# A Fourier stage whose token sums cover k = 0 to 256, with convolution taps moved into the attention

**Trace summary.** The page is one execution under the profiler, slowest core; times in us unless marked ns, Lnnn a source line. Parts: engine busy times, 40 slices in busy tenths (PEclk is TensorE's granted clock), DMA queues, the critical chain, the costliest instruction groups (busy, mean ns, idle before and its releaser), DMA issues.

```text
span 768.4 us, 8177 instructions
## 1 busy us (share of the span) xinstructions
PE 627.4 (82%) x3194; PEld 485.0 (63%) x3194; DVE 525.4 (68%) x666; ACT 332.8 (43%) x433; POOL 144.5 (19%) x91
## 2 busy tenths in 40 slices
PE   1779999999899969999599999931999999996300
PEld 0269679998665546555378888821788887875200
DVE  2571789999997776764734240498799888885197
ACT  4042223312113434556427030371488877784232
POOL 0010000029950000000031333001122211110362
PEclk9979999999999959999799999975899999999755
DMA  7945569844020300000411600099599999993352
GB/s 303 397 184 191 207 218 394 302 157 168 1 78 1 109 1 1 1 0 1 163 57 23 234 1 1 0 345 370 197 362 420 420 418 420 421 406 137 126 202 110
DMA packets 44942, 144.96 MB, mean 189 GB/s; under 512 B 7264, under 2 KB 16068, under 8 KB 37480
## 3 DMA queue, kind: packets, MB, share of 16 engines
q1 hardware_dynamic: 34568, 114.15, 38.9%
q0 software_dynamic: 5472, 20.45, 7.0%
q10 hardware_dynamic: 4864, 9.84, 3.3%
HBM read 124.34 MB, written 20.09 MB: 188 GB/s over the span
## 4 chain that ended last, share of the span: by engine, by line
PE 49%; DVE 24%; DMA 14%; ACT 7%; issue 3%; POOL 1%; ACTq 1%; SPq 0%; DVEq 0%; POOLq 0%
PE ps L547 8%; PE ps L548 8%; PE ps L549 8%; DMA m_raw<-in_moe_w_gate_dram 7%; DVE cy L1384 4%; PE ps L614 4%; DMA raw<-in_w_ada_dram 4%; PE ps L693 3%; DVE gu_lo L1750 2%; PE ps L819 2%; PE ps L822 2%; PE ps L821 2%; DMA h_rows<-h2k 2%; DVE w_lo L1342 2%; DVE dn L1519 2%
## 5 line engine op out<-in xcount | busy, mean ns | idle before, releaser
L1384 DVE SCALAR_TENSOR_TENSOR cy<-cu,tapw,cy 128x655 f32<-128x655 f32 x120 | 113.9, 949 | 3.6
L1750 DVE TENSOR_TENSOR gu_lo<-m_raw,gu_hi 128x2048 fp32r<-128x2048 f32 x34 | 77.6, 2290 | 16.5 <-ACT gu_hi L1119 15.8
L1119 ACT ACTIVATE gu_hi<-m_raw 128x2048 fp32r<-128x2048 f32 x34 | 65.0, 1916 | 18.1 <-DMA m_raw<-in_moe_w_gate_dram 16.0
L1270 POOL TENSOR_TENSOR w_lo<-raw,w_hi 128x2048 fp32r<-128x2048 f32 x7 | 32.3, 4608 | 189.4 <-ACT w_hi L1051 189.4
L547 PE MATMUL ps<-w_hi,mix 128*128 128x512 f32 x160 | 64.0, 400 | 4.3 <-DVE mix L1533 4.3
L548 PE MATMUL ps<-w_lo,mix 128*128 128x512 f32 x160 | 63.5, 397 | 0.0
L569 PE MATMUL ps<-hT,w_hi 128*128 128x320 f32 x192 | 59.9, 320 | 4.2 <-DVE hT L1365 4.2
L549 PE MATMUL ps<-w_hi,mix 128*128 128x512 f32 x160 | 63.3, 396 | 0.0
L821 PEld LDWEIGHTS ps<-gu_lo,xt_h 128*128 128x128 f32 x272 | 52.1, 192 | 11.7
L819 PE MATMUL ps<-gu_hi,xt_h 128*128 128x512 f32 x136 | 56.1, 413 | 3.8 <-DVE gu_lo L1750 3.7
L570 PE MATMUL ps<-hT,w_hi 128*128 128x320 f32 x192 | 58.8, 314 | 0.0
(11 more groups left out here) (324 smaller groups left out, 1418.5 us busy)
## 6 DMA issues: line engine op xcount, KB each, us to landing
raw<-in_w_ada_dram SPq DMA_DIRECT2D x24, 1024.0 KB, 8.3
m_raw<-in_moe_w_gate_dram SPq DMA_DIRECT2D x17, 1024.0 KB, 10.5
m_raw<-in_moe_w_up_dram SPq DMA_DIRECT2D x17, 1024.0 KB
m_raw<-in_moe_w_down_dram SPq DMA_DIRECT2D x17, 1024.0 KB, 15.7
raw<-in_w_in_dram SPq DMA_DIRECT2D x11, 1024.0 KB, 8.5
y_rows<-ys ACTq DMA_DIRECT2D x17, 512.0 KB
raw<-in_w_out_dram SPq DMA_DIRECT2D x8, 1024.0 KB, 5.5
y_rows<-pool_u POOLq DMA_DIRECT2D x1, 5120.0 KB, 26.7
```

Of the source, the lines that this page charges most:

```text
L1119: act.activation(gu_hi[q][:, :, u * FF:(u + 1) * FF], m_raw[3 * s + u][:, :].rearrange("p (k n) -> p k n", k=KB), ACT.Copy).then_inc((g_hi ...
L1384: ins = dve.scalar_tensor_tensor(out=cy[:, blk, :], in0=cu[:, blk, i:i + CY], scalar=w, in1=cy[:, blk, :], op0=MUL, op1=ADD)
L1750: dve.tensor_tensor(gu_lo[s][u][:, :, :], m_raw[3 * s + u][:, :].rearrange("p (k n) -> p k n", k=KB), gu_hi[q][:, :, u * FF:(u + 1) * FF]. ...
```

**Old kernel.**

| what | before |
|---|---|
| median of 3 runs | 771.64 us (771.18 to 773.87) |
| profiled execution, its own time | 770.2 us |
| its span | 768.4 us |
| TensorE busy (share of the span) | 627.4 us (82%) |
| VectorE busy | 525.4 us (68%) |
| ScalarE busy | 332.8 us (43%) |
| GpSimd busy | 144.5 us (19%) |
| mean granted clock of TensorE | 0.916 |
| chain that ended last | PE 49%, DVE 24%, DMA 14%, ACT 7% |
| `cy` steps of the convolution (L1384) | 120 on DVE, 113.9 us, 949 ns each |

**Reference program.**

```python
def fourier_mix(u):
    uh = u.reshape(B, L, FOURIER_HEADS, FOURIER_HEAD_CH).astype(jnp.float32)
    f = jnp.fft.fftn(uh, axes=(1, 3), norm='ortho').real
    return f.reshape(B, L, FOURIER_CH).astype(u.dtype)
...
y = lax.conv_general_dilated(u, w[:, None, :], ...)   # 31 taps, one filter per channel, 512 channels
```

**Modification.** A real sequence has a transform whose second half mirrors the first. The token sums are now made for k = 0 to 256 for the cosines and k = 1 to 255 for the sines; both lie in one 512 column table, loaded in one transfer where there were two. ScalarE writes each head's `fpq` in five copies where it wrote two: the two halves computed, the context part of both tables, and the mirrored halves, read in reverse, for the sines with scale -1. The two columns in which the sine sum is zero are set once by VectorE. The key splits, which ScalarE did one after each of its copies, are done two at a time. In the Fourier stage VectorE does 8 convolution steps where it did 26; the other 18 follow at the end of the attention units, three at each, as the loop there already does while steps are left. The pairs of PSUM banks that the Fourier products and the pooling products write are assigned anew, and what they wait for with them.

```diff
-N_DFT = 2
+HN = N_LAT // 2 + 1
...
-    PM_PAIR = (2, 0, 1, 3)
+    FM_PAIR = (0, 2, 1, 0)
+    PM_PAIR = (2, 1, 0, 3)
...
@@ TensorE
-        for n in range(8):
-            h, part = n // 2, n % 2
-            if n >= 3:
-                pe.wait_ge(fpq_made, n - 2)
-            out = pair((1 + n) % 3)
+        for h in range(4):
+            if h == 3:
+                pe.wait_ge(fpq_made, 1)
+            out = pair((1 + h) % 3, D).rearrange("p (a n) -> p a n", a=2)
             for t in range(LT):
-                half = raw[raw_count(STREAM.index(("dft", t // 2)))[0]][:, t % 2 * 1024 + part * 512:t % 2 * 1024 + (part + 1) * 512]
-                pe.matmul(out[:, 0:N_LAT], fu[:, t, h * P:(h + 1) * P], half, start=(t == 0), stop=(t == LT - 1))
-            pe.matmul(out[:, N_LAT:TOK], fu[:, LT, h * P:(h + 1) * P], cst[:, C_DPR + part * P:C_DPR + (part + 1) * P],
-                      start=True, stop=True).then_inc(fpq_ps, 1)
-            if n == 0:
+                chans = fu[:, t, h * P:(h + 1) * P]
+                pe.matmul(out[:, 0, 0:HN], chans, table[:, t, 0:HN], start=(t == 0), stop=(t == LT - 1))
+                pe.matmul(out[:, 1, 0:HN - 2], chans, table[:, t, HN:N_LAT], start=(t == 0), stop=(t == LT - 1))
+            for part in range(2):
+                mm = pe.matmul(out[:, part, HN:HN + P], fu[:, LT, h * P:(h + 1) * P], cst[:, C_DPR + part * P:C_DPR + (part + 1) * P], start=True, stop=True)
+            mm.then_inc(fpq_ps, 1)
+            if h == 0:
...
-            if n >= 2:
-                keys_T(n - 2)
+            else:
+                keys_T(2 * h - 2)
+                keys_T(2 * h - 1)
         for h in range(4):
-            pe.wait_ge(fpq_made, min(6 + h, 8))
+            pe.wait_ge(fpq_made, (3, 3, 4, 4)[h])
             if h == 3:
                 pe.wait_ge(fm_lo, 1)
-            out = pair(h % 3)
+            out = pair(FM_PAIR[h])
...
         for g in range(4):
-            if g < 2:
-                pe.wait_ge(fm_lo, g + 3)
-            elif g == 3:
+            if g < 3:
+                pe.wait_ge(fm_lo, g + 2)
+            else:
                 pe.wait_ge(kT_made, 6)
...
@@ ScalarE
-        for n in range(8):
-            act.wait_ge(fpq_ps, n + 1)
-            act.activation(fpq[:, n // 2, n % 2, :], pair((1 + n) % 3), ACT.Copy).then_inc(fpq_made, 1)
-            if n < 6:
...
-            if n >= 3:
-                keys_out(n - 3)
+        def spectrum(h):
+
+            act.wait_ge(fpq_ps, h + 1)
+            got = pair((1 + h) % 3, D).rearrange("p (a n) -> p a n", a=2)
+            act.activation(fpq[:, h, 0, 0:HN], got[:, 0, 0:HN], ACT.Copy)
+            act.activation(fpq[:, h, 1, 1:HN - 1], got[:, 1, 0:HN - 2], ACT.Copy)
+            act.activation(fpq[:, h, 0, HN:N_LAT], got[:, 0, HN - 2:0:-1], ACT.Copy)
+            act.activation(fpq[:, h, :, N_LAT:TOK], got[:, :, HN:HN + P], ACT.Copy)
+            act.activation(fpq[:, h, 1, HN:N_LAT], got[:, 1, HN - 3::-1], ACT.Copy, scale=-1.0).then_inc(fpq_made, 1)
+
+        key_high(0)
+        key_high(1)
+        spectrum(0)
+        for h in range(1, 4):
+            spectrum(h)
+            if h < 3:
+                key_high(2 * h)
+                key_high(2 * h + 1)
+            if h < 3:
+                keys_out(2 * h - 2)
+                keys_out(2 * h - 1)
+        keys_out(4)
         keys_out(5)
...
@@ VectorE
-        ins.then_inc(arow_step, 1)
+        link(ins)
+        dve.memset(fpq[:, :, 1, 0:HN:HN - 1], 0.0).then_inc(arow_step, 1)
...
             ins.then_inc(klo_made, 1)
-            conv(3)
-        conv(8)
+            conv(1)
+        conv(2)
...
@@ constants
-    dft = np.concatenate([np.cos(th) * scale, np.sin(th) * scale], axis=1).astype(np.float32)
+    dft = np.concatenate([np.cos(th[:, 0:HN]) * scale, np.sin(th[:, 1:HN - 1]) * scale], axis=1).astype(np.float32)
```

More of the change, by code:

```diff
@@ L74, in build @@
         STREAM.append(("w_in", j))
-    STREAM += [("dft", n) for n in range(N_DFT)]
-    WO_SLOT = [raw_of % NRAW for raw_of in (STREAM.index(("w_in", N_WIN - 2)), STREAM.index(("dft", 0)), STREAM.index(("dft", 1)), STREAM.index(("w_in", N_WIN - 1)))]
+    STREAM += [("dft", 0)]
+    WO_SLOT = [raw_of % NRAW for raw_of in (STREAM.index(("w_in", N_WIN - 2)), STREAM.index(("dft", 0)), STREAM.index(("ada", N_ADA - 1)), STREAM.index(("w_in", N_WIN - 1)))]
     ATT_SLOT = WO_SLOT[3]
@@ L392, in slot_free @@
             else:
-                sp.wait_ge(fpq_ps, 8)
+                sp.wait_ge(fpq_ps, 4)
         def w_out_chunk(i):
@@ L413, in _ @@
             else:
-                chunk(n, dft_d.rearrange("(t p) n -> p t n", p=P)[:, 2 * i:2 * i + 2, :], 2)
+                chunk(n, dft_d.rearrange("(t p) n -> p t n", p=P), LT)
         sp.wait_ge(qk_made, 1)
@@ L592, in over_channels @@
             return mm
-        for n in range(N_DFT):
-            wait_raw(pe, "dft", n)
+        table = wait_raw(pe, "dft", 0)[:, :].rearrange("p (t n) -> p t n", t=LT)
         def keys_T(kt):
@@ L947, in _, with key_high @@
         act.wait_ge(kB_set, 1)
-        for n in range(8):
-            act.wait_ge(fpq_ps, n + 1)
-            act.activation(fpq[:, n // 2, n % 2, :], pair((1 + n) % 3), ACT.Copy).then_inc(fpq_made, 1)
-            if n < 6:
[L952 to L956, removed]
-            if n >= 3:
-                keys_out(n - 3)
+        def key_high(kt):
+            ksrc = ck[:, :] if kt == 0 else qkv[:, kt - 1, 512:640]
+            if kt >= 2:
+                act.wait_ge(kT_ps, kt - 1)
+            act.activation(ks[kt % 2][:, 0, :, :, :], ksrc.rearrange("p (j d) -> p j d", j=KV).unsqueeze(2).broadcast_to([P, KV, 2, HD]),
+                           ACT.Copy).then_inc(khi_made, 1)
+        def spectrum(h):
[18 more added lines that the diff above has]
+        keys_out(4)
         keys_out(5)
@@ L1007, in _ @@
             act.wait_ge(fm_ps, h + 1)
-            act.activation(mix1[:, 4 + h, 0, :], pair(h % 3), ACT.Copy).then_inc(fm_hi, 1)
+            act.activation(mix1[:, 4 + h, 0, :], pair(FM_PAIR[h]), ACT.Copy).then_inc(fm_hi, 1)
             if h < 3:
@@ L1262, in _ @@
         pool.wait_ge(kB_set, 1)
-        pool.wait_ge(fpq_ps, 8)
+        pool.wait_ge(fpq_ps, 4)
         pool.memset(v1[:, :, :, 1, :], 1.0).then_inc(kB_set, 1)
@@ L1536, in _ @@
             dve.wait_ge(fm_hi, h + 1)
-            dve.tensor_tensor(mix1[:, 4 + h, 1, :], pair(h % 3), mix1[:, 4 + h, 0, :].bitcast(f32), SUB).then_inc(fm_lo, 1)
+            dve.tensor_tensor(mix1[:, 4 + h, 1, :], pair(FM_PAIR[h]), mix1[:, 4 + h, 0, :].bitcast(f32), SUB).then_inc(fm_lo, 1)
             if h < 3:
```

**Effect.** Run time went down by 1.7%.

The changed kernel takes 758.83 us (median of 4 runs, 757.55 to 760.77) against 771.41 us (median of 4) for the kernel before: a ratio of 0.9829, 95% interval 0.9801 to 0.9858, so 11 to 15 us (1.4 to 2.0%) less. The forecast was 758.3 us.

A forecast was written before the change was run, and what follows sets the result against it. The prediction took TensorE to bound the kernel in the Fourier stage, along its token sums. Its terms, -13.8 - 1 + 1.5 = -13.3 us, made 758.3 us, with a range of 753.5 to 765.0.

The forecast's parts named there:

- the 13.8 us: Fourier stage token sums on TensorE: halved columns save 3.44 us per head, 13.8 us over four heads, if ScalarE keeps up.
- ScalarE keeps up: Fourier stage: ScalarE needs about 4.5 us per head, five copies taking 2.0, against TensorE's 3.9 and 0.9; just fits.
- The bank order: Pooling products: they can start without waiting for the last Fourier split, which gives perhaps 1 us more.
- The attention: Attention units: VectorE's free time takes 16.2 us of moved steps; score tiles waiting for its maxima cost 1.5 us.
- The sum: Whole kernel: -13.8 for the token sums, -1 for the banks, +1.5 for the attention, in all -13.3 us.

**Why the prediction was right.**

**The main cause.** TensorE makes half the columns in the token sums, and nothing else in the stage takes its place. From the first sum to the products over channels the time fell from 32.84 to 19.23 us, 13.6 us, against the 13.8 us that the prediction had from four times the duration of one 512 column sum (3.44 us). With the sums made twice over in the changed kernel, so that TensorE has its old columns and all else stays, that stretch took 33.06 us and the whole kernel 772.17 us, 0.9998 of the kernel before (0.9981 to 1.0014): the whole gain is gone. In the trace a product of 257 columns takes 0.43 us and one of 512 takes 0.86, at a granted clock of 1.00. At 2.4 GHz that is four cycles for each column. Just ahead of the sums, at the same clock, the input projection's products of 512 columns, whose operands are split into high and low parts (fp32r), take 0.23 us each, about one cycle for each column. The Trainium skill, "FP8 and Floating Point Precision", section "TensorE Precision Notes", says that true FP32 makes four passes through the array; the trace agrees, with 0.86 us against 0.23.

**The step that the prediction left out.** It took the moved convolution steps for a price only, and asked whether ScalarE would keep up with the shorter stage, but not VectorE. The profile before answers that: VectorE was busy 24.59 us in 29.90 us of the stage, and TensorE was to need 19. With the 18 steps put back into the Fourier stage the changed kernel took 766.92 us, 0.9942 of the kernel before (0.9917 to 0.9967), where the whole change gives 0.9829: about 8.7 us, two thirds of the gain, is lost without the move. VectorE was then busy 31.58 of 32.72 us and TensorE waited 4.0 us for one split of the Fourier result, and more for the keys. The pooling products ended 10.0 us later than in the changed kernel, and the attention gave 1.4 us of it back; 3.1 of the 10.0 us are products at a granted clock of 0.50 (1.2 GHz) behind the 4.0 us wait, so that the waits for VectorE themselves cost some 7 us. The move of the steps alone, with full sums, gained nothing: 1.0023 (1.0004 to 1.0042). So the two parts don't add up; the halved sums make VectorE the next limit, and the move takes that limit away.

**ScalarE keeps up.** The prediction took five copies at 0.41 us each, 2.0 us, and 4.5 us per head with the keys, which "just fits". The step was mis-sized, on the safe side: the copies start 0.26 to 0.29 us apart, five take 1.34 us, and a head's turn takes 3.1 us of TensorE's 4.8. A duration in the trace was read as the time until the next one can start; it isn't, for short instructions back to back. The Trainium skill, "Perfetto Trace Analysis", section "DVE / Act Engine Instruction", says that the profiled time runs until the write is acknowledged; here each copy starts 0.10 to 0.15 us before the shown end of the one ahead, which agrees, though the trace does not show the acknowledgement by itself.

**The bank order.** The prediction expected perhaps 1 us from pooling products that no longer wait for the last Fourier split. From the start of the channel products to the end of the pooling products the time fell from 13.98 to 13.14 us, 0.84 us. Before, TensorE waited 0.6 us there for that split; in the changed kernel the pooling products follow without a gap. With the old bank order and the steps moved alone it was 13.99 us, with the new order and the sums made twice 13.14 us. The bank order was not changed alone, so that it is the cause is read from the wait and not shown by a run of its own.

**The attention.** The prediction put 1.5 us on 18 steps of 0.90 us. From one set of reciprocals to that two units later the changed kernel takes 19.93 us, the kernel before 19.32 us and the changed kernel without those steps 19.30 us; the pair of units behind it takes 19.67 us with the steps, 19.37 us before and 19.38 us without them. That is 0.6 and 0.3 us; the last six of the steps, in the two units after those, cost nothing (14.82 us with them, 14.84 before and without). In all it is 0.9 us for 16.2 us of work: the idle time of VectorE there (6.7 of 20 us) took the rest. In the profiled runs this 0.9 us doesn't show in the whole attention, which is 112.37 us before and 112.34 after. Both have a stretch behind the pooling products in which TensorE's granted clock is 0.50, the lower of its two levels: 271 to 291 us before, behind 3 us of which TensorE was busy for 1.07, and 259 to 276 us after, behind 4 us of which it was busy for 1.23. The way from the pooling products to the first reciprocals took 41.4 us before and 40.4 us after, with no moved step in it; over the profiled runs of six kernels it took 39.9 to 41.4 us. What decides where the clock returns was not tried.

**The sum.** -13.6 for the sums, -0.8 for the banks and +0.9 for the attention make -13.5 us, where the prediction had -13.3 and the measured ratio gives 11 to 15 us. In the profiled pair the output projection starts 14.5 us earlier, counted from the first sum, and the span ends 12.5 us earlier. Of the difference, 1.1 us lies ahead of the first sum, which started at 222.81 us and not at 221.73; over the profiled runs of six kernels it started at 221.08 to 222.81 us. The other 0.9 us lies behind the start of the output projection. In the experts, the first products of the gate and up projections (L819 before, L821 after) spread over 170.4 us from the first to the last, and over 168.7 us before; in the profiled runs of six kernels it was 168.7 to 170.4 us, and no run was made to find what moves it. The prediction had none of these three terms, the 0.9 us of the low clock stretch, the 1.1 us ahead of the sums and the 0.9 us behind the attention; together they take about 1 us of the sum back in this pair, and that they come to no more is luck.

**What to carry to other kernels.**

When the engine that bounds a stage is given half its work, add up every other engine's work in that stage against the new length, not against the old one: here VectorE's 24.6 us were hidden behind 30 us and would have been the limit at 19. Filler work belongs where an engine waits for others; here 16.2 us of it cost 0.9 us in the attention, because two thirds of the stretch were busy and the filler stood mostly where the engine waited. For runs of short copies take the distance between their starts from the trace, not their durations.

**What the runs showed of the hardware.**

ScalarE's copies that read PSUM with a negative step ran at the pace of the forward ones (0.26 us from start to start for 255 columns of float32). With the steps put back, one wait of 4.0 us on TensorE was followed by a granted clock of 0.50, the lower of its two levels, for the next 5 us and more (0.70 in the mean over 9.70 us), and the products behind the wait took 2.05 and 1.71 us in place of 0.86. I had sized that experiment by the waits alone, 7.5 us in the stage; it measured 10.0, of which 3.1 were those slower products.
